# Turning the gate's operand by DMA instead of TensorE in the last stage of a hybrid decoder layer

## The chip, the cores and the metric

One Trainium2 chip, eight cores, one program on each; every core works on one of eight prompts and on 16 of the 128 sample sequences, and no core sends anything to another. The metric is the time of one execution on the device in microseconds, that of the slowest core, and the median of several runs.

## The reference

One layer: a norm, one input projection that feeds a gated recurrence and a causal convolution, an output projection, a feed-forward block, and at the end a gated per-layer embedding and the final norm. The change touches only the last lines:

```
def _rmsnorm(x, g):
    return x * rsqrt(mean(x * x, axis=-1) + EPS) * g

h = h + (silu(xn2 @ w_ffn_gate) * (xn2 @ w_ffn_up)) @ w_ffn_down
gate = sigmoid(_rmsnorm(h, norm_ple) @ w_ple_gate)
h = h + gate * (p_l @ w_ple_proj)
y = _rmsnorm(h, norm_final)
```

Per core there are 2048 prompt tokens and 64 sample tokens; the model width is 1024, the feed-forward width 2816, the embedding 256.

## The kernel before

The prompt is cut into 16 tiles of 128 tokens (0 to 15); the 64 sample tokens are "tile 16". The order of each engine's work is written out by hand, one function for each engine (`sync` for SP's DMA queue, `pool` for GpSimd, `pe` for TensorE, `act` for ScalarE, `dve` for VectorE); an engine takes its instructions in that order, and the lines `e.wait_ge(*W(name, i))` make it wait for a signal of another. The last stage, from about 675 us of the span on, runs over the tiles, tokens on the partitions:

- SP loads the residual `hd` of a tile (`load_hd`, four buffers), and stores the result `yp`; the load for tile i + 4 follows the store of tile i.
- TensorE: `down(i, half)` (L1153), 22 matmuls for each half of the columns, one PSUM bank each; `turn3(i)` (L1174) turns the normed tile `xn3` in eight 128x128 blocks against an identity; `gate_half(i, half)` (L1181), eight matmuls with `wpg` on the turned tile `xn3T` and two with `wpp` on the embedding. In the loop (L1219) the gates run two tiles behind: down(i, 0), gates(i - 2), down(i, 1), turn3(i - 1).
- VectorE: `h2` adds a down half to `hd`; `x3_turned` (L2130) copies the turned tile out of PSUM and multiplies it with the norm's weights, which lie one for each partition there; `gated` multiplies the sigmoid with the embedding's projection, `h3` adds it, `out_y` (L2152) is the final norm: one instruction that multiplies with the token's factor and the weights `gfin`.
- ScalarE: `h2_norm` (L1634) sums the squares of `hd` and, when GpSimd has made the factor, writes the scaled tile `xn3` as bf16; `gate` is the sigmoid, `h3_square` the squares for the final norm.
- GpSimd: `rstd(n, i)` makes the factor of a tile in two small instructions (L520, and the power L522), and it issues the loads of the embedding tiles.

The sample tile goes through the stage feature-major: `sum_S`, `mean_S`, `rs_S`, `spread_S` and `scaled_S` sum its squares on TensorE, make the factor on VectorE and GpSimd, spread it on TensorE, and multiply. With n = 2 this is the norm ahead of the gate, with n = 3 the final norm, which ends the program together with tile 15.

Of the kernel before, what the change touches and what calls it, by code (L numbers as in the profile page):

```python
# [111 lines left out]
def build_once(counts, places, places_t):  # L112
# [21 lines left out]
    vecs = din("vecs", [128, 64])  # L134
    convw = din("convw", [128, 4 * 31])
    convp = din("convp", [128, 4 * 4 * 8])
    nfin = din("nfin", [1, D])
    yp = dout("yp", [2048, D]); ys = dout("ys", [128, 8 * TS])
    shp = dout("shp", [4, 128, 128]); scp = dout("scp", [30, 512])
    shs = dout("shs", [NSEQ, 4, 128, 128]); scs = dout("scs", [NSEQ, 30, 512])  # L140
# [180 lines left out]
    def sync(e):  # L321
# [149 lines left out]
        def load_hd(i):  # L471
            if i < 4:
                e.wait_ge(*W("ff_ps1", NU - 1))
                for s in (range(3) if i == 0 else ()):
                    e.wait_ge(C.of("h1_out%d" % s), C.last("h1_out%d" % s))
            else:
                e.wait_ge(*W("y", i - 4))
            e.dma_start(out=hd[i % 4][:, 0:512] if i == 16 else hd[i % 4][:], in_=h1sT if i == 16 else h1s[tok(i), :]).then_inc(*Dm("hd_in%d" % (i % 4), i))

        for i in range(4):  # L480
            load_hd(i)
        for i in range(15):
# [212 lines left out]
    def pe(e):  # L695
# [485 lines left out]
        def gate_half(i, half):  # L1181
            bk = bank(("pg", i, half), "sig", i, half)
            if i == 0:
                e.wait_ge(*W("w_pg%d" % half))
            e.wait_ge(*W("xn3T", i))
            for k in range(8):
                ins = e.matmul(bk[:], lhsT=xn3T[:, i % 2, k, :], rhs=wpg[:, half, k, :], start=(k == 0), stop=(k == 7))  # L1187
            ins.then_inc(*N("pg_ps", i, half))
            B.drop(("pg", i, half))
            bk = bank(("pp", i, half), "prod", i, half)  # L1190
            if i == 0:
                e.wait_ge(*W("w_pp"))
# [26 lines left out]
        for i in range(15):  # L1219
            down(i, 0)  # L1220
            if i >= 2:
                gates(i - 2)
            down(i, 1)
            if i:
                turn3(i - 1)
        down(15, 0)
        gates(13)
        down_S()
        turn3(14)
        down(15, 1)  # L1230
        sum_S(2)
        gate_half(14, 0)
# [10 lines left out]
    def act(e):  # L1243
# [35 lines left out]
        def sq_S(n):  # L1279

            if n == 1:
                k = XTOK_AT[("x2T", 16)]
                e.wait_ge(*W("h1", 16, 1))
                e.wait_ge(*W(XTOK[k - 2][0] + "_ps", XTOK[k - 2][1]))
            elif n == 2:
                e.wait_ge(*W("h2", 16, 1))
                e.wait_ge(*W("x3T_ps", 14))
            else:
                e.wait_ge(*W("h3", 16))
                e.wait_ge(*W("xn3T", 16))  # L1290
            a(squares_S(n), h16(16) if n == 1 else hd[0][:, 0:512], AF.Square).then_inc(*N("sq16", n))
# [342 lines left out]
        def h2_norm(i):  # L1634
            r = rows(i)
            x = xn3[i % 2][:r, :]
            e.wait_ge(*W("h2", i, 1))
            if i >= 2:
                e.wait_ge(*W("x3T_ps", i - 2))
            a(x, hd[i % 4][:r, :], AF.Square, accum_out=ss[:r, 2, i:i + 1]).then_inc(*N("ss2", i))  # L1640
            e.wait_ge(*W("rs2", i))
            e.wait_ge(*W("ss2", i))
            a(x, hd[i % 4][:r, :], AF.Copy, ss[:r, 2, i:i + 1]).then_inc(*N("xn3", i))

        def gate(i, halves=(0, 1)):
            r = rows(i)
# [20 lines left out]
        e.wait_ge(*W("y_out1", 13))  # L1667
        a(yb[:, 1, 0:512], B.at(("pg", 16, 0))[:], AF.Sigmoid).then_inc(*N("sig", 16, 1))
        h3_square(14)
        sq_S(3)  # L1670
        gate(15, (0,))
        gate(15, (1,))
        h3_square(15)

# [1 line left out]
    def dve(e):  # L1676
# [453 lines left out]
        def x3_turned(i):  # L2130
            r = rows(i)
            e.wait_ge(*W("x3T_ps", i))
            if i >= 2:
                e.wait_ge(*W("pg_ps", i - 2, 1))
            e.tensor_tensor(out=xn3T[:, i % 2, :, :r], in0=P.at(("x3T", i))[:, 0:8 * r].rearrange("p (k t) -> p k t", t=r),
                            in1=vec[:, 16:24].unsqueeze(2).to_broadcast([128, 8, r]), op=ALU.mult).then_inc(*N("xn3T", i))

        def gated(i, halves=(0, 1)):
            r = rows(i)
# [18 lines left out]
            e.scalar_tensor_tensor(out=yb[:r, i % 3, :], in0=hd[i % 4][:r, :], scalar=ss[:r, 3, i:i + 1], in1=gfin[:r, :], op0=ALU.mult, op1=ALU.mult).then_inc(*N("y", i))  # L2158

        for i in range(15):  # L2160
            h2(i, 0)
            if i >= 2:
                gated(i - 2)
                h3(i - 2)
            h2(i, 1)
            if i:
                x3_turned(i - 1)
            if i >= 2:
                out_y(i - 2)
        h_ = hd[0][:, 0:512]  # L2170
        h2(15, 0)
        gated(13)
        h3(13)
        e.wait_ge(*W("dn_ps", 16, 1))
        e.wait_ge(*W("hd_in0", 16))
        e.tensor_tensor(out=h_, in0=h_, in1=B.at(("dn", 16, 0))[:], op=ALU.add).then_inc(*N("h2", 16, 1))
        x3_turned(14)
        out_y(13)
        h2(15, 1)
        mean_S(2)  # L2180
        e.wait_ge(*W("h2", 16, 1))
        gain_S(2)
        e.wait_ge(*W("pg_ps", 14, 1))
        scaled_S(2, xn3T[:, 0, :, :TS]).then_inc(*N("xn3T", 16))
        C.also(("n16", 2), "xn3T", 16)
        gated(14, (0,))
        gated(14, (1,))
        x3_turned(15)
        h3(14)
        e.wait_ge(*W("pp_ps", 16, 1))  # L2190
        e.wait_ge(*W("sig", 16, 1))
# [2 lines left out]
        e.wait_ge(*W("sq16", 2))  # L2194
        e.wait_ge(*W("gn16", 2))
        e.tensor_tensor(out=h_, in0=h_, in1=yb[:, 1, 0:512], op=ALU.add).then_inc(*N("h3", 16))
        out_y(14)
        gain_S(3)
        for half in range(2):
            sl = slice(512 * half, 512 * half + 512)  # L2200
            gated(15, (half,))
            e.wait_ge(*W("prod", 15, half))
            if half == 0:
                e.wait_ge(*W("xn3", 15))
                e.tensor_tensor(out=hd[3][:, sl], in0=hd[3][:, sl], in1=yb[:, 0, sl], op=ALU.add).then_inc(*N("h3", 15, 0))
# [85 lines left out]
```

## Time and profile before

| what | value |
|---|---|
| median of 3 runs (lowest to highest) | 927.41 us (926.63 to 930.39) |
| the profiled execution | 925.66 us |
| its span, first to last instruction, core 5 | 924.0 us |
| spans of the eight cores | 920.2 to 924.0 us |
| busy: TensorE, VectorE, ScalarE, GpSimd | 96%, 47%, 41%, 18% of the span |
| share of the chain of waits | TensorE 80%, VectorE 7%, ScalarE 4%, DMA 2% |
| SP's DMA queue | 40409 packets, 68.33 MB |

The profile shows one execution on its slowest core. PE is TensorE, PEld its weight loads, DVE VectorE, ACT ScalarE, POOL GpSimd, SP the queue that issues most DMAs. A row of a timeline has the start, the duration, the engine, the line and what is written from what; in brackets, how long the engine was idle before and who released it. Matmuls overlap, so a row's duration in the timeline is longer than the step from one to the next; the chain of waits shows the steps.

### The profile page before, as it was taken

Reading aid. Unit: us, or ns where it says so; the run is one execution under the profiler, and the core shown is the slowest. Engines: PE = TensorE matmul, PEld = TensorE weight load, DVE = VectorE, ACT = ScalarE, POOL = GpSimd, SP = SyncE. Lnnn points to the kernel's source line nnn. Section 1 sums busy time; section 2 is a strip of 40 time slices with the busy share of each in tenths; the row PEclk is TensorE's granted clock in tenths of the full one; section 3 lists DMA queues with packets and bytes.
Section 4 is the critical chain, followed back from the end, with each engine's and each line's share of the span. In section 5 each row is a group of like instructions: output and inputs, shape, how many; then the busy total and the mean of one; then the engine's idle time right before and its main releaser. Section 6 shows DMA issues by size and latency. Waiting matters only on the chain.

```text
span 924.0 us, 17029 instructions; the slowest of 8 cores (920.2 to 924.0 us)
## 1 busy us (share of the span) xinstructions
PE 886.1 (96%) x5791; PEld 460.4 (50%) x5791; DVE 436.1 (47%) x670; ACT 383.1 (41%) x679; POOL 163.1 (18%) x289
## 2 busy tenths in 40 slices
PE   3999999999999999999999999999999999999995
PEld 2454455445455544444764645646454444444463
DVE  3375587487566754597322211212213444444445
ACT  2674766685475556545321211111123333333323
POOL 6413103101300311232110000100011122121112
PEclk9998999999999999999999999999999999999998
DMA  9966637506667683953099860410641232332311
GB/s 184 157 158 143 108 70 227 163 13 167 184 79 167 167 225 101 192 149 92 13 146 168 120 92 1 63 30 1 91 103 32 68 97 71 75 95 52 97 61 58
DMA packets 70124, 98.81 MB, mean 107 GB/s; under 512 B 4363, under 2 KB 53131, under 8 KB 70025
## 3 DMA queue, kind: packets, MB, share of 16 engines
q1 hardware_dynamic: 40409, 68.33, 26.6%
q0 software_dynamic: 29632, 29.40, 23.1%
q8 instruction: 50, 0.82, 0.4%
q14 instruction: 33, 0.27, 0.1%
HBM read 100.83 MB, written 27.13 MB: 138 GB/s over the span
## 4 chain that ended last, share of the span: by engine, by line
PE 80%; DVE 7%; issue 5%; ACT 4%; DMA 2%; POOL 1%; DVEq 0%; ACTq 0%; SPq 0%; POOLq 0%
PE pg L879 31%; PE pg L1161 16%; PE pg L735 10%; PE pg L1187 6%; PE pg L852 4%; PE pg L767 3%; PE pg L1195 1%; PE pt L717 1%; DMA hist<-sc 1%; DVE L L1757 1%; PE pg L733 1%; PE pt L1178 1%; DMA hst<-xp 1%; ACT V L1246 1%; ACT L L1247 1%
## 5 line engine op out<-in xcount | busy, mean ns | idle before, releaser
L879 PE MATMUL pg<-xn2T,slot 128*128 128x512 bf16 (+1 forms) x1600 | 289.3, 342 | 0.0
L879 PEld LDWEIGHTS pg<-xn2T,slot 128*128 128x128 bf16 x1600 | 155.3, 98 | 128.9 <-issue 3.8
L1991 DVE TENSOR_TENSOR hid<-hid,pg 128x512 bf16<-128x512 bf16 (+1 forms) x110 | 65.3, 594 | 207.7 <-PE pg L879 202.2
L1161 PE MATMUL pg<-wdn,hid 128*128 128x512 bf16 x704 | 156.7, 379 | 0.0
L1246 ACT ACTIVATE hid<-pg 128x512 bf16<-128x512 f32 (+1 forms) x110 | 57.3, 521 | 220.9 <-PE pg L879 220.9
L1161 PEld LDWEIGHTS pg<-wdn,hid 128*128 128x128 bf16 x704 | 68.3, 98 | 79.3
L520 POOL TENSOR_SCALAR ss<-ss 128x1 f32<-128x1 f32 (+1 forms) x65 | 23.8, 366 | 376.1 <-ACT junk L1246 195.3
L735 PE MATMUL pg<-xnT_odd,win 128*128 128x512 bf16 x256 | 60.6, 392 | 2.6 <-DVE xnT_odd L1682 1.6
L2128 DVE TENSOR_TENSOR hd<-hd,pg 128x512 f32<-128x512 f32 x32 | 22.0, 688 | 82.3 <-PE pg L1161 82.3
L735 PE MATMUL pg<-xnT_even,win 128*128 128x512 bf16 x256 | 59.1, 388 | 1.9 <-DVE xnT_even L1682 1.5
L1187 PE MATMUL pg<-wpgs,xn3T 128*128 128x512 bf16 x256 | 60.5, 379 | 0.0
L852 PE MATMUL pg<-wout,cat 128*128 128x512 bf16 x256 | 56.4, 379 | 0.0
L2144 DVE TENSOR_TENSOR yb<-yb,pg 128x512 f32<-128x512 f32 x32 | 21.9, 687 | 44.4 <-ACT yb L1246 44.4
L735 PEld LDWEIGHTS pg<-xnT_odd,win 128*128 128x128 bf16 x256 | 24.9, 100 | 34.7 <-issue 9.1
L735 PEld LDWEIGHTS pg<-xnT_even,win 128*128 128x128 bf16 x256 | 25.0, 100 | 33.1 <-issue 5.9
L1246 ACT ACTIVATE yb<-pg 128x512 f32<-128x512 f32 x33 | 19.6, 596 | 50.7 <-PE pg L1187 48.3
L1187 PEld LDWEIGHTS pg<-wpgs,xn3T 128*128 128x128 bf16 x256 | 24.8, 98 | 29.6
L852 PEld LDWEIGHTS pg<-wout,cat 128*128 128x128 bf16 x256 | 24.8, 98 | 28.9
L522 POOL TENSOR_TENSOR ss<-ss,mhalf 128x1 f32<-128x1 f32 (+1 forms) x65 | 36.7, 564 | 10.0 <-POOL ss L520 0.8
L1246 ACT ACTIVATE xn<-hd 128x1024 bf16<-128x1024 f32 x16 | 16.9, 1057 | 46.9 <-DVE hd L2128 46.9
L717 PE MATMUL pt<-ident_b,xtok 128*128 128x128 bf16 (+1 forms) x264 | 20.7, 229 | 14.0 <-DVE xtok L1841 12.9
L1246 ACT ACTIVATE ybj<-hd 128x1024 bf16<-128x1024 f32 x16 | 16.9, 1056 | 36.1 <-DVE hd L2150 32.6
(254 smaller groups left out, 1118.7 us busy)
## 6 DMA issues: line engine op xcount, KB each, us to landing
u<-uds SPq DMA_DIRECT2D x64, 135.0 KB, 3.5
hst<-xp SPq DMA_DIRECT2D x16, 512.0 KB, 7.2
h1s<-hst SPq DMA_DIRECT2D x16, 512.0 KB, 3.8
hd<-h1s SPq DMA_DIRECT2D x16, 512.0 KB, 5.7
yp<-yb SPq DMA_DIRECT2D x15, 512.0 KB, 3.8
xst<-xp SPq DMA_DIRECT2D x11, 512.0 KB, 6.7
win<-w_in POOLq DMA_DIRECT2D x5, 1024.0 KB, 24.6
slot<-wg POOLq DMA_DIRECT2D x5, 1024.0 KB, 13.1
```

Of the source, the lines that this page charges most:

```text
L520: e.tensor_scalar(out=ss[:r, n, i:i + 1], in0=ss[:r, n, i:i + 1], scalar1=1.0 / D, scalar2=EPS, op0=ALU.mult, op1=ALU.add).then_inc(*N("ms ...
L522: e.tensor_tensor(out=ss[:r, n, i:i + 1], in0=ss[:r, n, i:i + 1], in1=mhalf[:r, 0:1], op=ALU.pow).then_inc(*N("rs%d" % n, i))
L717: ins = e.transpose(out=pk[:, k * r:(k + 1) * r], in_=xtok[:r, at_, k * 128:(k + 1) * 128], identity=ident_b[:r, :r])
L735: ins = e.matmul(bk[:], lhsT=w[:, k, 128 * n:128 * n + 128], rhs=xnT_of(g)[:, k, :], start=(k == 0), stop=(k == 7))
L767: ins = e.matmul(bk[32 * b:32 * b + 32, :], lhsT=diag[:, c, 8 * b + m, :], rhs=u4[:, c % 2, b, 4 * m:4 * m + 512], start=(m == 0), stop=(m ...
L852: ins = e.matmul(bk[:], lhsT=lhs, rhs=wout[:, half, k, :], start=(k == 0), stop=(k == 7))
L879: ins = e.matmul(bk[:, :cn], lhsT=w[:, k, 128 * n:128 * n + 128], rhs=xn2T[min(col, 3)][:, k, c0 - 512 * min(col, 3):c0 - 512 * min(col, 3 ...
L1161: ins = e.matmul(bk[:], lhsT=hid[:, k, tok(i)], rhs=wd[:, k, 512 * half:512 * half + 512], start=(k == 0), stop=(k == 21))
L1187: ins = e.matmul(bk[:], lhsT=xn3T[:, i % 2, k, :], rhs=wpg[:, half, k, :], start=(k == 0), stop=(k == 7))
L1246: return e.activation(out=out, in_=in_, func=func, scale=scale, **more)
L1991: e.tensor_tensor(out=h_, in0=h_, in1=B.at(("ff", k_, 1))[:, :cn], op=ALU.mult).then_inc(*N("hid", k_))
L2128: e.tensor_tensor(out=hd[i % 4][:r, sl], in0=hd[i % 4][:r, sl], in1=B.at(("dn", i, half))[:r, :], op=ALU.add).then_inc(*N("h2", i, half))
```

## The change

The norm's weights now lie along the free dimension (`gple`, a copy of `norm_ple` for each partition, loaded by SP). VectorE's `h2_norm` multiplies `hd` with the token's factor and the weights in one instruction and writes `xn3`; ScalarE keeps only the squares. For tiles 0 to 14 SP turns `xn3` into `xn3T` with a transposing DMA (`turn_x3`), and the gate's matmuls wait for that DMA; tile 15 is still turned by TensorE, and a plain copy takes it out of PSUM. At the end, `out_y(14)` moves behind `mean_S(3)`, `gain_S(3)` behind the first half of tile 15, and on ScalarE the first sigmoid of tile 15 ahead of the squares of the samples.

```diff
@@ SP
+        def turn_x3(i):
+            e.wait_ge(*W("xn3", i))
+            if i >= 2:
+                e.wait_ge(*W("pg_ps", i - 2, 1))
+            e.dma_start_transpose(out=xn3T[:, i % 2, :, :], in_=xn3[i % 2][:]).then_inc(*Dm("x_in%d" % (i % 2), "x3", i))
-        for i in range(4):
-            load_hd(i)
+        load_hd(0)
+        load_hd(1)
+        e.dma_start(out=gple[:], in_=nple.partition_broadcast(128)).then_inc(*Dm("gfin"))
+        load_hd(2)
+        load_hd(3)
+        turn_x3(0)
+        turn_x3(1)
         for i in range(15):
...
             if i + 4 < NT:
                 load_hd(i + 4)
+            if i + 2 < 15:
+                turn_x3(i + 2)
@@ TensorE
-            e.wait_ge(*W("xn3T", i))
+            e.wait_ge(*(W("xn3T", i) if i == 15 else W("x_in%d" % (i % 2), "x3", i)))
...
             down(i, 1)
-            if i:
-                turn3(i - 1)
...
         down_S()
-        turn3(14)
         down(15, 1)
@@ ScalarE
-                e.wait_ge(*W("x3T_ps", 14))
+                e.wait_ge(*W("x_in0", "x3", 14))
...
-            a(x, hd[i % 4][:r, :], AF.Copy, ss[:r, 2, i:i + 1]).then_inc(*N("xn3", i))
...
         h3_square(14)
+        gate(15, (0,))
         sq_S(3)
-        gate(15, (0,))
         gate(15, (1,))
@@ VectorE
+        def h2_norm(i):
+            e.wait_ge(*W("rs2", i))
+            e.wait_ge(*W("ss2", i))
+            e.wait_ge(*W("h2", i, 1))
+            if i == 0:
+                e.wait_ge(*W("gfin"))
+            e.scalar_tensor_tensor(out=xn3[i % 2][:], in0=hd[i % 4][:], scalar=ss[:, 2, i:i + 1], in1=gple[:], op0=ALU.mult, op1=ALU.mult).then_inc(*N("xn3", i))
...
         for i in range(15):
+            if i:
+                h2_norm(i - 1)
             h2(i, 0)
...
             h2(i, 1)
-            if i:
-                x3_turned(i - 1)
             if i >= 2:
                 out_y(i - 2)
...
-        out_y(14)
-        gain_S(3)
         for half in range(2):
             gated(15, (half,))
...
             if half == 0:
...
+                gain_S(3)
...
         mean_S(3)
+        out_y(14)
         scaled_S(3, per_feature(yb[:, 1, 0:512])).then_inc(*N("y", 16))
```

The order of SP's queue in the stage, before (`hd_122` to `hd_125` are the four buffers of `hd`):

```order
L478 DMA hd_125<-h1s 128x1024 [waits s_ff_ps1]
L484 DMA yp<-yb 128x1024 [waits s_y]
L478 DMA hd_122<-h1s 128x1024 [waits s_y]
L484 DMA yp<-yb 128x1024 [waits s_y]
L478 DMA hd_123<-h1s 128x1024 [waits s_y]
```

and with the change (`xn_0_128` and `xn_1_129` are the two buffers of `xn3`):

```order
L490 DMA gple<-nple 128x1024
L479 DMA hd_124<-h1s 128x1024 [waits s_ff_ps1]
L479 DMA hd_125<-h1s 128x1024 [waits s_ff_ps1]
L486 DMA_TRANSPOSE xn3T<-xn_0_128 128x8x128 [waits s_xn3]
L486 DMA_TRANSPOSE xn3T<-xn_1_129 128x8x128 [waits s_xn3]
L497 DMA yp<-yb 128x1024 [waits s_y]
L479 DMA hd_122<-h1s 128x1024 [waits s_y]
L486 DMA_TRANSPOSE xn3T<-xn_0_128 128x8x128 [waits s_xn3,s_pg_ps]
L497 DMA yp<-yb 128x1024 [waits s_y]
L479 DMA hd_123<-h1s 128x1024 [waits s_y]
L486 DMA_TRANSPOSE xn3T<-xn_1_129 128x8x128 [waits s_xn3,s_pg_ps]
```

One transposing DMA per tile has come in behind the load of `hd`, and it waits for the normed tile and for the gate that last read its target.

VectorE over one tile in the middle of the loop, before:

```order
L2128 TENSOR_TENSOR hd_124<-hd_124,pg 128x512
L2144 TENSOR_TENSOR yb<-yb,pg 128x512 x2
L2150 TENSOR_TENSOR hd_122<-hd_122,yb 128x1024
L2128 TENSOR_TENSOR hd_124<-hd_124,pg 128x512
L2135 TENSOR_TENSOR xn3T<-pt,vec 128x1024
L2158 SCALAR_TENSOR_TENSOR yb<-hd_122,ss,gfin 128x1024
```

and with the change:

```order
L2146 SCALAR_TENSOR_TENSOR xn_1_129<-hd_123,ss,gple 128x1024
L2137 TENSOR_TENSOR hd_124<-hd_124,pg 128x512
L2159 TENSOR_TENSOR yb<-yb,pg 128x512 x2
L2165 TENSOR_TENSOR hd_122<-hd_122,yb 128x1024
L2137 TENSOR_TENSOR hd_124<-hd_124,pg 128x512
L2173 SCALAR_TENSOR_TENSOR yb<-hd_122,ss,gfin 128x1024
```

The copy of the turned tile out of PSUM is gone from between the second `h2` and the final norm, and the norm of the tile before stands ahead of the first `h2`.

VectorE from tile 14's last sum to the end, before:

```order
L2158 SCALAR_TENSOR_TENSOR yb<-hd_124,ss,gfin 128x1024 [waits s_h3,s_rs3]
L1719 TENSOR_TENSOR hd_122<-hd_122,vec 128x512 [waits s_samples_act]
L2144 TENSOR_TENSOR yb<-yb,pg 128x512 [waits s_pp_ps,s_sig]
L2205 TENSOR_TENSOR hd_125<-hd_125,yb 128x512 [waits s_prod,s_xn3]
L2207 TENSOR_TENSOR hd_125<-hd_125,yb 128x512 [waits s_prod]
L1710 TENSOR_SCALAR ss<-pg 64x1 [waits s_samples_pe]
L1726 TENSOR_TENSOR yb<-hd_122,pg 128x512 [waits s_h3,s_samples_pe,s_samples_dve]
```

and with the change:

```order
L2159 TENSOR_TENSOR yb<-yb,pg 128x512 [waits s_pp_ps,s_sig]
L2219 TENSOR_TENSOR hd_125<-hd_125,yb 128x512 [waits s_prod,s_xn3]
L1728 TENSOR_TENSOR hd_122<-hd_122,vec 128x512 [waits s_samples_act]
L2159 TENSOR_TENSOR yb<-yb,pg 128x512 [waits s_pp_ps,s_sig]
L2222 TENSOR_TENSOR hd_125<-hd_125,yb 128x512 [waits s_prod]
L1719 TENSOR_SCALAR ss<-pg 64x1 [waits s_samples_pe]
L2173 SCALAR_TENSOR_TENSOR yb<-hd_124,ss,gfin 128x1024 [waits s_h3,s_rs3]
L1735 TENSOR_TENSOR yb<-hd_122,pg 128x512 [waits s_h3,s_samples_pe,s_samples_dve]
```

The final norm of tile 14 stood first and now stands between `mean_S(3)` (the 64x1 row) and `scaled_S(3)`, and the samples' gain has gone behind the first sum of tile 15.

## Rows read from the trace of the kernel before

**Rows 1.** One stretch of the stage: busy time of each engine, granted clock, DMA share.

```profile
704.00:718.00 14.00, 14.00 (x72) 6.60 (x71) 6.30 (x7) 4.38 (x8) 2.76 (x5) 1.00 0.30 81
```

**Rows 2.** Chain of waits, one period: start, us, what.

```profile
708.67 0.45 PE pt L1178 x8
709.12 4.75 PE pg L1161 x22
713.87 1.73 PE pg L1187 x8
715.59 0.43 PE pg L1195 x2
...
722.93 0.45 PE pt L1178 x8
```

**Rows 3.** All instructions of the turning line: count, ns, first and last start.

```profile
L1178 PE MATMUL pt<-ident_b,xn x128: 219/219/220, 694.2 to 905.8; 128*128 128x128 bf16 x128
```

**Rows 4.** Groups of instructions, 690 to 924: busy us, mean ns, idle before.

```profile
L2135 DVE TENSOR_TENSOR xn3T<-pt,vec 128x1024 bf16<-128x1024 bf16 x16 | 19.5, 1218 | 0.0
L2158 DVE SCALAR_TENSOR_TENSOR yb<-hd,ss,gfin 128x1024 f32<-128x1024 f32 x15 | 19.1, 1277 | 0.9 <-POOL ss L522 0.9
...
L1246 ACT ACTIVATE xn<-hd,ss 128x1024 bf16<-128x1024 f32 x15 | 17.2, 1148 | 28.2 <-POOL ss L522 28.2
```

**Rows 5.** Timeline, tile 0's norm and its first gate.

```profile
687.19 0.18 POOL L520 TENSOR_SCALAR ss<-ss 128x1 f32<-128x1 f32 x1 [9.04 <-ACT xn L1246]
687.52 0.57 POOL L522 TENSOR_TENSOR ss<-ss,mhalf 128x1 f32<-128x1 f32 x1
688.24 1.15 ACT L1246 ACTIVATE xn<-hd,ss 128x1024 bf16<-128x1024 f32 x1 [1.22 <-POOL ss L522]
...
699.44 1.89 PE L1187 MATMUL pg<-wpgs,xn3T 128*128 128x512 bf16 x8
```

**Rows 6.** Timeline, tile 2's norm and tile 0's store.

```profile
710.59 1.27 DVE L2158 SCALAR_TENSOR_TENSOR yb<-hd,ss,gfin 128x1024 f32<-128x1024 f32 x1
710.65 0.19 ACT L1246 ACTIVATION_READ_ACCUMULATOR xn<-hd 128x1 f32 x1
710.99 0.92 POOL L520 TENSOR_SCALAR ss<-ss 128x1 f32<-128x1 f32 x1 [2.33 <-ACT xn L1246]
711.93 0.34 SPq L484 DMA_DIRECT2D yp<-yb  x1
```

**Rows 7.** DMA queues (packets, MB, share) and issues (KB each, us to landing).

```profile
q1 hardware_dynamic: 40409, 68.33, 26.6%
...
hd<-h1s SPq DMA_DIRECT2D x16, 512.0 KB, 5.7
...
xn2T<-x2s SPq DMA_DIRECT2D x4, 512.0 KB, 11.4
...
yp<-yb SPq DMA_DIRECT2D x2, 256.0 KB, 2.4
```

**Rows 8.** Timeline of the tail.

```profile
900.94 0.69 DVE L1719 TENSOR_TENSOR yb<-hd,vec 128x512 f32<-128x512 f32 x1
...
901.07 0.97 POOL L566 TENSOR_TENSOR ss<-ss,mhalf 64x1 f32<-64x1 f32 x1 [6.96 <-DVE ss L1710]
...
910.56 0.19 ACT L1246 ACTIVATION_READ_ACCUMULATOR ybj<-hd 128x1 f32 x1
...
911.96 1.28 DVE L2158 SCALAR_TENSOR_TENSOR yb<-hd,ss,gfin 128x1024 f32<-128x1024 f32 x1 [0.92 <-POOL ss L522]
...
912.72 0.60 ACT L1246 ACTIVATE yb<-pg 128x512 f32<-128x512 f32 x1 [0.41 <-PE pg L1187]
...
913.16 0.69 DVE L1719 TENSOR_TENSOR hd<-hd,vec 128x512 f32<-128x512 f32 x1
...
916.62 0.14 DVE L1710 TENSOR_SCALAR ss<-pg 64x1 f32<-64x1 f32 x1
...
916.91 0.54 POOL L566 TENSOR_TENSOR ss<-ss,mhalf 64x1 f32<-64x1 f32 x1 [5.05 <-DVE ss L1710]
```

More of the change, by code:

```diff
@@ L136, in build_once @@
     convp = din("convp", [128, 4 * 4 * 8])
-    nfin = din("nfin", [1, D])
+    nfin = din("nfin", [1, D]); nple = din("nple", [1, D])
     yp = dout("yp", [2048, D]); ys = dout("ys", [128, 8 * TS])
@@ L233, in build_once @@
     wpp = at("wpps", 99328, [128, 2, D], BF16)
+    gple = at("gple", 103424, [128, D], F32)
     gfin = at("gfin", 107520, [128, D], F32)
@@ L1638, in h2_norm @@
             if i >= 2:
-                e.wait_ge(*W("x3T_ps", i - 2))
+                e.wait_ge(*W("x_in%d" % (i % 2), "x3", i - 2))
             a(x, hd[i % 4][:r, :], AF.Square, accum_out=ss[:r, 2, i:i + 1]).then_inc(*N("ss2", i))
-            e.wait_ge(*W("rs2", i))
-            e.wait_ge(*W("ss2", i))
-            a(x, hd[i % 4][:r, :], AF.Copy, ss[:r, 2, i:i + 1]).then_inc(*N("xn3", i))
         def gate(i, halves=(0, 1)):
@@ L2128, in h2, with x3_turned @@
             e.tensor_tensor(out=hd[i % 4][:r, sl], in0=hd[i % 4][:r, sl], in1=B.at(("dn", i, half))[:r, :], op=ALU.add).then_inc(*N("h2", i, half))
[L2130 to L2136, printed above, removed]
+        def h2_norm(i):
[5 more added lines that the diff above has]
+            e.scalar_tensor_tensor(out=xn3[i % 2][:], in0=hd[i % 4][:], scalar=ss[:, 2, i:i + 1], in1=gple[:], op0=ALU.mult, op1=ALU.mult).then_inc(*N("xn3", i))
+        def x3_turned():
+            e.wait_ge(*W("x3T_ps", 15))
+            e.wait_ge(*W("pg_ps", 13, 1))
+            e.tensor_copy(out=xn3T[:, 1, :, :], in_=P.at(("x3T", 15))[:, 0:1024].rearrange("p (k t) -> p k t", t=128)).then_inc(*N("xn3T", 15))
         def gated(i, halves=(0, 1)):
@@ L2170, in dve @@
         h_ = hd[0][:, 0:512]
+        h2_norm(14)
         h2(15, 0)
@@ L2176, in dve @@
         e.tensor_tensor(out=h_, in0=h_, in1=B.at(("dn", 16, 0))[:], op=ALU.add).then_inc(*N("h2", 16, 1))
-        x3_turned(14)
         out_y(13)
@@ L2182, in dve @@
         gain_S(2)
+        h2_norm(15)
         e.wait_ge(*W("pg_ps", 14, 1))
@@ L2187, in dve @@
         gated(14, (1,))
-        x3_turned(15)
+        x3_turned()
         h3(14)
@@ L2271 @@
     shared = dict(convp=cwp, w_in=f(w_in[0]), w_out=f(w_out[0]), wg=f(w_ffn_gate[0]), wu=f(w_ffn_up[0]), wd=f(w_ffn_down[0]),
-                  wpg=f(w_ple_gate[0]), wpp=f(w_ple_proj[0]), vecs=vecs, convw=cw, nfin=f(norm_final).reshape(1, D))
+                  wpg=f(w_ple_gate[0]), wpp=f(w_ple_proj[0]), vecs=vecs, convw=cw, nfin=f(norm_final).reshape(1, D), nple=f(norm_ple).reshape(1, D))
     in_maps = []
```

## The prediction

> **What bounds the kernel now.** I read the stretches first: in a stretch of 14 us of the last stage (tiles of 128 tokens: down projection, gate, final norm) TensorE is busy all 14.00 us at a granted clock of 1.00, that is its upper level of 2.4 GHz, while VectorE has 6.30, ScalarE 4.38 and the DMA engines a share of 0.30 [rows 1]. So a microsecond taken from TensorE here is a microsecond off the end, and what is put on the others is free until it is late for TensorE. Next the chain of waits, which shows what one period is made of [rows 2]: the eight turning matmuls of one tile 0.45 us, two down halves of 4.75, and two gate halves of 1.73 + 0.43 each, 14.27 together; from one turn to the next the rows give 722.93 - 708.67 = 14.26. No wait stands between them. There are 128 turning matmuls, 8 for each of 16 tiles [rows 3].
>
> **What goes from TensorE.** `turn3` of tiles 0 to 14 is dropped, tile 15 keeps it: 15 x 0.45 = 6.75 us off the path [rows 2, 3]. The period becomes 13.81 us.
>
> **What VectorE and ScalarE exchange.** ScalarE loses its scaling copy, 15 times 1148 ns; VectorE loses the copy out of PSUM with the weights, 1218 ns, and gains `h2_norm`, priced by the final norm's instruction of the same form and size, 1277 ns [rows 4]. VectorE stays near 6.4 us in 13.81, so this costs nothing; TensorE's period covers it, and without that cover it would be 0.06 us per tile. Its place matters more: `h2_norm(i)` now stands ahead of `h2(i+1, 0)` and waits for GpSimd. For tile 0 GpSimd's pair is undisturbed: 0.18 for the first, the power 0.33 after that one's start and 0.57 long, to 688.09 [rows 5]. For tile 2 the sum of squares is read out at 710.65 + 0.19 = 710.84 and GpSimd starts at 710.99; at tile 0's pace its power would end at 711.89. But there its first instruction took 0.92, because VectorE's final norm ran from 710.59 to 711.86: GpSimd came free only at its end [rows 6]. That final norm now starts some 1.1 us earlier, as the PSUM copy ahead of it is gone, so it is over before GpSimd begins. `h2_norm(2)` then runs 712.05 to 713.32, and `h2(3, 0)`, queued behind it, can start only when its down half is done, 708.67 + 4.75 = 713.42 [rows 2]. Nothing is late. If the holding of GpSimd stays, the norm ends 0.75 later, `h2(3, 0)` too, and its bank is wanted a whole period after that: still nothing.
>
> **What the DMA turn must meet.** SP issues the turn after the store of `y` and the load of `hd`, and nothing that is due soon stands behind it: the next store comes a period later. The turn is issued at about 713.45 (SP acts 0.07 us after its release, 711.93 against 711.86 [rows 6]). TensorE wants the tile at gates(2): 708.67 + 4.75 + 4.32 + 4.75 + 4.75 = 727.24 [rows 2]. So it has 13.8 us. If it must wait in SP's queue behind the load of `hd`, issued at about 711.3 now that the final norm is earlier and landing 5.7 us later at 717.0 [rows 7], it has 10.2. Tile 0 is tighter: the norm would run 688.24 to 689.51, the turn is issued at 689.6 and gates(0) begins at 699.44 less one turn, 698.99 [rows 5]: 9.4 us, with no load ahead of it.
>
> The trace has no transposing DMA, so I bound it by landing times [rows 7]. Below: 2.4 us, a store of the same 256 KB in whole rows. Above: 11.4 us, the load of twice the bytes into a feature-major tile in eight pieces per partition. I take 6.2 us: the turned tile has 128 x 8 = 1024 rows of 256 bytes, and SP's queue took 0.266 x 16 x 924 us / 40409 = 97 ns for a packet [rows 7], so 1024 x 97 / 16. This is nearest to what the tile is written as. Even behind the load it lands at 723.2, 4.0 us early; tile 0 lands at 695.8, 3.2 us early. The turn costs nothing on the path. A gain beyond the 6.75 is excluded, as TensorE has no other wait here.
>
> Against this the Trainium skill has a rule: "VectorE: DVE Perf Modes", in the section on the three transpose paths, gives a DMA transpose of 128x128 as 1309 ns against 390 on TensorE, and its rules send a transpose to TensorE where PSUM will do. Here TensorE's eight took 0.45 us of the path [rows 2], far less than eight times that figure. By the page eight blocks in turn would be an estimated 10.5 us by DMA, tile 0 would stop TensorE for 1.1 us, others for up to 0.3, and the sum would be a gain of 4.2 us, not 7.15. "Advanced Engine Details and Errata", section X-Bar Transpose, says the opposite: transposing DMAs as fast as plain ones. No run here shows either.
>
> **Other edits.** `gple`, 512 KB more, is the third load of five at 676; it is wanted at 688.2, and the load after it at 699, against a median landing of 5.7 us for such a load [rows 7]: nothing. ScalarE's square of tile i now waits for the turn of tile i-2, 14 us old by then: nothing. `sq_S(2)` waits for the turn of tile 14; TensorE does down(15, 0), gates(13), down_S and down(15, 1) before it asks for the result, one block more than stands between turn and gate elsewhere: nothing.
>
> **The tail.** In the end VectorE runs the final norm of tile 14 (911.96, 1.28 us) and the sample's gain (913.16, 0.69) ahead of tile 15's products; its `mean_S(3)` starts at 916.62 [rows 8]. Now ScalarE does the sigmoid of tile 15's first half right after the square of tile 14 (910.56 + 0.19), some 910.9 to 911.5. VectorE: product 911.6, sum 912.45, gain 913.15 to 913.85, product 913.85 (the second sigmoid ends at 912.72 + 0.60 = 913.32, in time), sum 914.6 to 915.3, `mean_S(3)` at 915.2: 1.4 us earlier. But the final norm of tile 14 then follows at once, 915.37 to 916.65, and GpSimd, which starts 0.15 after `mean_S`, wants its power in just this time. The trace has that case: behind `mean_S(2)` VectorE's gain ran 900.94 to 901.63 and GpSimd's power took 0.97 instead of 0.54, ending 0.41 after VectorE [rows 8]. So the power ends at 916.65 + 0.41 = 917.06 instead of 917.45, and the tail gains 0.4 us, not 1.4. The bounds are 0 and 1.4; I take 0.4, as the row is of the same two instructions. The late store of tile 14 (issued 916.7) has left the queue before the samples' store at about 919.5, since half of its bytes land in 2.4 us [rows 7].
>
> **Sum.** 6.75 + 0.4 = 7.15 us. The profiled execution took 925.66 us (span 924.0), so it would take 918.5; the median of the runs, 927.41, stands 1.75 above it, and gives 920.3. About 0.5%, 4.6 us, is what a measurement of this kernel can tell from no change.
>
> **Rivals.**
> 1. *GpSimd isn't held in the tail.* It starts before VectorE's norm, and the whole 1.4 us comes: gain 8.15, 919.3. For it: the two start 0.1 us apart; against: the row at 901.07.
> 2. *The turn takes as long as the slowest like load, behind the load of `hd`.* With 11.4 us it lands at 728.4, 1.2 late. A stop at gates(i) gives the next tile that time back (its own turn was already under way), so about every second of the 13 tiles from 2 on stops, 7 x 1.2 = 8.1 us; tile 0 adds 689.6 + 11.4 - 698.99 = 2.0. Loss 10.1 - 7.15 = 3.0: 930.4, within 0.5%. For it: the 11.4 row is the only one that writes a feature-major tile. Against: twice the bytes. The skill's 1309 ns, above, comes out between this and my forecast, at 923.2.
> 3. *Slower: the turn moves in pieces smaller than its rows.* With 128-byte pieces there are 2048 at 97 ns on 16 engines, 12.45 us: it lands at 729.45, 2.2 late, 7 x 2.2 = 15.4 and 3.05 for tile 0, less 7.15: 11.3 us slower, 938.7. The loss outweighs the gain from about 11.0 us per turn and passes 0.5% from 11.6, that is pieces of under about 137 bytes. For it: elements change partition, two bytes each. Against: nothing in the trace shows such pieces in an operation made for it.
>
> **How the numbers follow.** Forecast 0.66, rival 1 0.08 (both faster by over 0.5%: 0.74), rival 2 0.11 (the same), rival 3 0.15 (slower). The range of 8 in 10 goes from 918, somewhat under rival 1, to 926, partway to rival 2: a turn that is late for tile 0 alone (2.0, gain 5.15, 922.3) or by half of rival 2's 10.1 (925.3) lies inside. Left out are rival 3 and the far half of rival 2.
>
> **What would show it.** After: 13.8 us between gates of one tile and the next, with no TensorE wait on the DMA; the chain of waits still TensorE's; landing of the turn below 9 us. In the tail, a GpSimd power stretched to over 1.5 us behind `mean_S(3)` and an end of VectorE 0.4 us nearer to TensorE's last gate. Wrong if TensorE waits at the gate line for the transposing DMA, if the period is over 14.26, or if VectorE's added norm holds up the down halves.

## The result, and the profile after

| what | before | with the change |
|---|---|---|
| median (lowest to highest), 4 runs each | 927.40 us (926.63 to 930.39) | 920.37 us (918.96 to 922.86) |
| ratio to before, 95% interval | | 0.9924 [0.9905, 0.9943] |
| the profiled execution, its span | 925.66, 924.0 us (core 5) | 918.96, 917.3 us (core 2) |
| busy: TensorE, VectorE, ScalarE, GpSimd | 886.1, 436.1, 383.1, 163.1 us | 881.3, 439.2, 364.8, 154.5 us |

Medians and ratios, here and below, leave out the executions in which the cores of one die ran several per cent longer at a lower granted clock.

The same stretch of the stage as [rows 1], with the same columns (length, busy time of PE, PEld, DVE, ACT and POOL, granted clock, DMA share, GB/s):

```profile
704.00:718.00 14.00, 14.00 (x67) 6.33 (x66) 6.46 (x7) 3.51 (x7) 2.04 (x5) 1.00 0.34 84
```

TensorE is still busy all the time at the upper level, ScalarE has less. The chain of waits, answering to [rows 2]:

```profile
704.50 9.50 PE pg L1176 x44
714.00 1.73 PE pg L1202 x8
715.73 0.43 PE pg L1210 x2
716.16 1.73 PE pg L1202 x8
717.88 0.43 PE pg L1210 x2
718.32 9.50 PE pg L1176 x44
```

The two down halves now follow each other without a turn between them, and the period is 718.32 - 704.50 = 13.82 us, where it was 14.26. No wait on a DMA stands in it. The line of the transposing DMAs (count, ns that SP spends on one, first and last start; then the time from issue to landing), and SP's queue, answering to [rows 3, 7]:

```profile
L486 SPq DMA_TRANSPOSE xn3T<-xn x15: 1237/1238/1377, 690.8 to 879.9; - x15
...
DMA to landing us min/median/max: 3.0/5.1/6.6
```

```profile
q1 hardware_dynamic: 56393, 72.79, 29.8%
```

A turn lands 3.0 to 6.6 us after its issue, and SP's queue has (56393 - 40409) / 15 = 1066 packets more for each turn (the load of `gple` among them), close to the 1024 rows of 256 bytes that were assumed. Tile 2, answering to [rows 6]:

```profile
710.03 1.28 DVE L2173 SCALAR_TENSOR_TENSOR yb<-hd,ss,gfin 128x1024 f32<-128x1024 f32 x1
...
711.57 0.19 POOL L535 TENSOR_SCALAR ss<-ss 128x1 f32<-128x1 f32 x1 [2.33 <-ACT xn L1258]
...
711.91 0.55 POOL L537 TENSOR_TENSOR ss<-ss,mhalf 128x1 f32<-128x1 f32 x1
712.22 0.37 SPq L479 DMA_DIRECT2D hd<-h1s  x1
...
712.70 1.29 DVE L2146 SCALAR_TENSOR_TENSOR xn<-hd,ss,gple 128x1024 bf16<-128x1024 f32 x1 [1.39 <-POOL ss L537]
...
714.13 1.25 SPq L486 DMA_TRANSPOSE xn3T<-xn  x1
714.17 0.69 DVE L2137 TENSOR_TENSOR hd<-hd,pg 128x512 f32<-128x512 f32 x1 [0.19 <-PE pg L1176]
```

GpSimd's first instruction takes 0.19, not 0.92, as VectorE's final norm is over (711.31) before it begins. The new norm ends at 713.99, and the add behind it, at 714.17, waits for TensorE. The turn is issued at 714.13 and wanted at 727.81.

The tail, answering to [rows 8]. The samples' gate matmuls (the row of 64) start at 900.52 here and at 906.19 before, so 5.67 us lie between the two frames:

```profile
900.52 2.03 PE L1223 MATMUL pg<-xn3T,wpgs 128*128 128x64 bf16 x64 [0.20 <-DVE xn3T L1735]
```

```profile
901.48 0.68 DVE L2151 COPY xn3T<-pt 128x1024 bf16<-128x1024 bf16 x1
```

```profile
904.89 0.60 ACT L1258 ACTIVATE yb<-pg 128x512 f32<-128x512 f32 x1 [0.34 <-PE pg L1202]
...
907.05 0.60 ACT L1258 ACTIVATE yb<-pg 128x512 f32<-128x512 f32 x1 [1.04 <-PE pg L1202]
```

```profile
907.75 0.69 DVE L2159 TENSOR_TENSOR yb<-yb,pg 128x512 f32<-128x512 f32 x1
...
909.15 0.14 DVE L1719 TENSOR_SCALAR ss<-pg 64x1 f32<-64x1 f32 x1
909.22 1.27 DVE L2173 SCALAR_TENSOR_TENSOR yb<-hd,ss,gfin 128x1024 f32<-128x1024 f32 x1
...
909.43 1.46 POOL L581 TENSOR_TENSOR ss<-ss,mhalf 64x1 f32<-64x1 f32 x1 [3.67 <-DVE ss L1719]
...
911.72 0.40 PE L916 MATMUL pg<-dgS,ones_f 64*128 64x64 f32 x2 [3.37 <-POOL dgS L585]
...
912.29 0.69 DVE L1735 TENSOR_TENSOR yb<-hd,pg 128x512 f32<-128x512 f32 x1 [1.81 <-PE pg L916]
912.90 1.41 DVE L2232 SCALAR_TENSOR_TENSOR yb<-hd,ss,gfin 128x512 f32<-128x512 f32 x2
```

`mean_S(3)` starts 8.63 us after the samples' gate (10.43 before). GpSimd's power is 1.46 us long and ends 0.40 after tile 14's norm on VectorE; experiment 7 shows that this norm holds it.

**Where the time went.** From the first add of tile 0 (680.34 before, 681.37 after) to the samples' gate it was 225.85 us and is 219.15: 6.70 less. From there to the end of the span it was 17.81 and is 16.78: 1.03 less. The stage itself began 1.03 us later on this core (over the eight cores of one execution that start differs by up to 3.7 us before), so the two profiled executions differ by 6.70.

### The profile page after: what moved, and what is told of

Same layout as the page of the kernel before. It is cut to its first block, busy times and chain, and to the rows that moved or that the text cites. A ratio compares the mean times of both kernels' runs of the same rounds, so it can differ in the third digit from the quotient of the medians.

```text
span 917.3 us, 16777 instructions; the slowest of 8 cores (914.1 to 917.3 us)
## 1 busy us (share of the span) xinstructions
PE 881.3 (96%) x5671; PEld 454.2 (50%) x5671; DVE 439.2 (48%) x671; ACT 364.8 (40%) x663; POOL 154.5 (17%) x289
## 3 DMA queue, kind: packets, MB, share of 16 engines
q1 hardware_dynamic: 56393, 72.79, 29.8%
## 4 chain that ended last, share of the span: by engine, by line
PE 86%; DVE 4%; issue 3%; ACT 3%; DMA 1%; POOL 1%; DVEq 0%; ACTq 0%; SPq 0%; POOLq 0%
PE pg L894 32%; PE pg L1176 17%; PE pg L750 11%; PE pg L1202 6%; PE pg L867 5%; PE pg L748 4%; PE pg L782 3%; PE pg L1210 1%; PE pt L732 1%; DMA hst<-xp 1%; PE pg L1185 1%; DVE ctmp L2014 1%; ACT V L1258 0%; PE pg L811 0%; ACT junk L1258 0%
## 5 line engine op out<-in xcount | busy, mean ns | idle before, releaser
L1176 PE MATMUL pg<-wdn,hid 128*128 128x512 bf16 x704 | 154.4, 379 | 0.0
L535 POOL TENSOR_SCALAR ss<-ss 128x1 f32<-128x1 f32 (+1 forms) x65 | 13.8, 213 | 381.0 <-ACT junk L1258 197.1
L750 PE MATMUL pg<-xnT_odd,win 128*128 128x512 bf16 x256 | 58.0, 380 | 2.6 <-DVE xnT_odd L1691 1.6
L1766 DVE TENSOR_TENSOR_SCAN L<-mask,L 128x512 f32<-128x512 bf16 x16 | 19.5, 1219 | 27.3 <-ACT L L1259 27.3
```

What stands on the lines that cost most here:

```text
L750: ins = e.matmul(bk[:], lhsT=w[:, k, 128 * n:128 * n + 128], rhs=xnT_of(g)[:, k, :], start=(k == 0), stop=(k == 7))
L1176: ins = e.matmul(bk[:], lhsT=hid[:, k, tok(i)], rhs=wd[:, k, 512 * half:512 * half + 512], start=(k == 0), stop=(k == 21))
```

## The experiments

The theory: the gain is TensorE's turning time and a smaller piece in the tail, and the turn by DMA is free because a whole period covers it. Each time stands with the ratio to the kernel before on the same chip. The table has two lengths of the profiled execution: from tile 0's first add to the samples' gate matmuls on the slowest core, and from there to the end of the span, mean of the eight cores. The runs were spread over several chips, so that times are compared within a chip, or by their ratios.

| kernel | median us | ratio, 95% interval | stage | tail |
|---|---|---|---|---|
| before | 927.40 | | 225.85 | 17.65 |
| the change | 920.37 | 0.9924 [0.9905, 0.9943] | 219.15 | 16.72 |
| the change again | 919.30 | 0.9916 [0.9902, 0.9929] | 219.15 | 16.59 |
| turns alone | 919.55 | 0.9923 [0.9910, 0.9936] | 218.45* | 17.15 |
| tail order alone | 925.90 | 0.9992 [0.9983, 1.0001] | 225.63* | 16.70 |
| norm moved alone | 925.87 | 0.9994 [0.9985, 1.0004] | 225.85 | 16.81 |
| tile 15 by DMA | 919.25 | 0.9925 [0.9913, 0.9937] | 219.15 | 16.67 |
| eight DMAs of one block | 924.04 | 0.9971 [0.9961, 0.9981] | 224.03 | |
| a turn a tile later | 1011.24 | 1.0913 [1.0890, 1.0937] | 311.43 | |
| tile 14's norm last | 920.50 | 0.9928 [0.9914, 0.9941] | | 18.31 |
| factor on VectorE | 918.37 | 0.9910 [0.9898, 0.9923] | | 16.30 |
| factor on VectorE, tile 15 by DMA | 918.64 | 0.9910 [0.9897, 0.9924] | | 16.45 |
| turn ahead of the load | 917.91, one run | | | |

\* Here the first add waited for its load of `hd`, 0.2 to 0.7 us longer, which shortens this length and nothing else.

**1. The turns alone, and the tail's order alone.** The first keeps before's order in the tail; this is its edit against the change. The second is the kernel before with the new order only, the same moves the other way round:

```diff
-        gate(15, (0,))
         sq_S(3)
+        gate(15, (0,))
...
+        out_y(14)
+        gain_S(3)
...
-                gain_S(3)
...
         mean_S(3)
-        out_y(14)
...
```

> The change without its reordering of the tail: tiles 0 to 14 turned by DMA, but the final norm of tile 14 and the samples' gain stand where they stood. Theory (TensorE's 15 turns give 6.75 us, the tail some 1 us): from the first h2 to the samples' gate matmuls 219.1 us as with the whole change (225.85 before); from there to the end of the span 17.3 us (17.81 before, 16.78 with the change), since the plain copy of tile 15 (0.68 us for 1.22) still comes; the time 0.5 us over the change's. Rival (the reordering alone gives the tail's gain): 17.8 for the tail, 1.0 us over. Rival (the turns give less, the tail more): more than 220 us for the first part.

> The kernel before with the reordering of the tail alone, all tiles turned by TensorE. Theory: 225.85 us from the first h2 to the samples' gate matmuls, and a tail of 17.2 us (0.6 less than before), so a ratio of 0.999, no difference that can be measured; GpSimd's power behind mean_S(3) takes 1.4 us, held by the final norm of tile 14. Rival (GpSimd isn't held, the stretched power of the change has another cause): power at 0.55 us and a tail of 16.4.

The turns bring nearly all: the stage is as short as in the change (219.15 on the cores where the first add did not wait for its load). Without the new order GpSimd's power was not held (0.54) but began later. With the order alone it was held, as the theory had it, and its rival falls. Turns alone, then the tail's order alone:

```profile
910.98 0.54 POOL L581 TENSOR_TENSOR ss<-ss,mhalf 64x1 f32<-64x1 f32 x1 [5.05 <-DVE ss L1719]
```

```profile
916.25 1.46 POOL L566 TENSOR_TENSOR ss<-ss,mhalf 64x1 f32<-64x1 f32 x1 [3.27 <-DVE ss L1710]
```

The tails don't add: the order alone takes 0.95 us off (17.65 - 16.70), where 0.6 was expected, the turns alone 0.50, both 0.93 to 1.06. By the rows, most of the 0.50 comes from an operation that the prediction took for equal: tile 15's copy out of PSUM without the weights takes 0.68 us, the multiplication took 1.22, and with the copy `mean_S(3)` starts 10.01 us behind the samples' gate, not 10.43. With the new order the sigmoids wait for TensorE anyway (0.34 and 1.04, above): `mean_S(3)` starts at 8.63 with the long operation (the order alone) as with the short one (the change).

**2. The norm moved alone.** The control for the loop: the norm on VectorE and the new tail, but all tiles turned by TensorE:

```diff
@@ SP
-        turn_x3(0)
-        turn_x3(1)
...
-            if i + 2 < 15:
-                turn_x3(i + 2)
@@ TensorE
             down(i, 1)
+            if i:
+                turn3(i - 1)
...
+        turn3(14)
         down(15, 1)
...
@@ VectorE
             h2(i, 1)
+            if i:
+                x3_turned(i - 1)
...
```

> The change without its transposing DMAs: the norm stays on VectorE with the weights applied ahead, ScalarE stays without its scaling copy, the tail keeps the change's order, but TensorE turns all sixteen tiles as before, and a plain copy takes each out of PSUM. Theory (the gain in the loop is the 15 x 0.45 us that TensorE no longer spends, and nothing of it comes from what ScalarE and VectorE exchange): the period is 14.26 us, from the first add of tile 0 to the samples' gate matmuls it takes 225.8 us as before (the change: 219.15), and only the tail's 0.7 to 1.1 us are left of the gain: 926.0 to 926.6 us, ratio 0.998 to 1.000. Rival (part of the gain is ScalarE's 17 us of copies, or the norm that no longer passes from GpSimd over ScalarE): the stretch is 1 to 3 us shorter than 225.8, and the time 923 to 925 us.

The chain of waits (two turns, a period apart) and the two ends of the stage:

```profile
709.32 0.45 PE pt L1189 x8
...
723.58 0.45 PE pt L1189 x8
```

```profile
680.99 0.69 DVE L2136 TENSOR_TENSOR hd<-hd,pg 128x512 f32<-128x512 f32 x1 [4.29 <-PE pg L1172]
```

```profile
906.84 2.03 PE L1219 MATMUL pg<-xn3T,wpgs 128*128 128x64 bf16 x64 [0.20 <-DVE xn3T L1734]
```

The period is 14.26 and the stage 225.85 us, as before. The exchange between ScalarE and VectorE is worth nothing in the loop, as forecast; the rival falls.

**3. Tile 15 by DMA too.** No turning matmul is left in the stage:

```diff
-            if i + 2 < 15:
+            if i + 2 < 16:
...
-        turn3(15)
...
-        x3_turned()
```

> Tile 15 turned by DMA too. There is less work ahead of its gate: with the change its norm ends at 899.3 of the span and its gate would start at 902.4 without TensorE's turn. Theory (a turn lands 3.0 to 5.1 us after its issue, the queue being empty): it lands at 902.5 to 904.5, TensorE stops for 0.1 to 2.1 us, saves 0.45; the end is 0.3 us earlier to 1.7 us later than with the change, likeliest 0.5 later. Rival (the turn is as good as free wherever it stands): 0.45 us earlier, no stop of TensorE at the gate.

```profile
899.19 1.22 SPq L486 DMA_TRANSPOSE xn3T<-xn  x1
...
902.64 1.89 PE L1202 MATMUL pg<-wpgs,xn3T 128*128 128x512 bf16 x8
```

Theory and rival each missed a half. TensorE shows no wait at tile 15's gate, 3.45 us after the issue: the samples' gate covers the turn, which landed 3.0 us after its issue, with no load ahead of it. Nor is anything gained: the samples' gate now waits 0.65 us for VectorE instead of 0.20 behind the turning matmuls.

**4. Eight DMAs of one block.** The same bytes in eight instructions:

```diff
-            e.dma_start_transpose(out=xn3T[:, i % 2, :, :], in_=xn3[i % 2][:]).then_inc(...)
+            for k in range(8):
+                e.dma_start_transpose(out=xn3T[:, i % 2, k, :], in_=xn3[i % 2][:, 128 * k:128 * k + 128]).then_inc(...)
```

> Each turn cut into eight transposing DMAs of one 128x128 block, the same bytes in the same rows. If SP's 1.24 us for a turn is a cost of each instruction and blocks go one after the other, SP needs 9.9 us for a tile and the last block lands some 13 us after the first issue: tile 0 stops TensorE for about 3.5 us and other tiles are at the edge, 4 to 8 us slower than the change. If 1.24 us is the cost of its bytes or rows, an eighth for each block, the last lands 5 to 6 us after the first issue and the time is that of the change within 1 us.

TensorE's waits (total, times, longest); SP's queue; two stretches around the wait, on the slowest core; and the stretch behind the same wait on core 5:

```profile
PE pg L1203 <- DMA xn3T<-xn: 3.0, 1, 3.0
```

```profile
719.63 10.95 SPq L487 DMA_TRANSPOSE xn3T<-xn  x8
```

```profile
698.00:703.80 5.80, 2.75 (x12) 1.08 (x11) 1.97 (x2) 0.16 (x2) 0.74 (x2) 1.00 0.12 24
703.80:708.00 4.20, 4.16 (x12) 1.59 (x13) 0.19 (x1) 0.60 (x1) 0.00 (x0) 0.59 0.15 31
```

```profile
703.34:707.54 4.20, 4.20 (x20) 1.94 (x21) 0.69 (x1) 0.65 (x2) 0.00 (x0) 1.00 0.14 30
```

SP spends 1.23 us (median) on an instruction of one block, as much as on one of eight, so a turn takes 10.95 us of SP. Only tile 0 is late, once, by 3.04 us, and on the slowest core it pays again: after TensorE had been busy 2.75 of 5.80 us the granted clock was 0.59 over the next 4.20, mostly the lower level of 1.2 GHz, which costs 4.2 x 0.41 = 1.7 us. With 3.04 that is 4.7; the stage is 4.9 longer, and the time 4.5 us above that of the turns alone beside it. Not every core pays twice. Each stops for 2.7 to 3.2 us, but on four of the eight (core 5 with the longest stop among them) the granted clock stayed at 1.00, and their stage is 221.65 to 222.36 us; on the four others it is 223.59 to 225.15. What decides it is not shown.

By the Trainium skill, "VectorE: DVE Perf Modes", the section on the three transpose paths, a 128x128 block costs 1309 ns by DMA. For an instruction of one block the 1.23 us of SP are near it, and the prediction's estimate of 10.5 us for eight is near the 10.95; to its landing one block took longer, 2.4 us (median). For one instruction of eight blocks the measurement decides otherwise: 1.24 us of SP, and 3.0 us to landing when it is alone.

**5. The cover taken away.** The turn of a tile is issued one store later:

```diff
-        turn_x3(1)
...
-            if i + 2 < 15:
-                turn_x3(i + 2)
+            if i + 1 < 15:
+                turn_x3(i + 1)
```

> The change with the cover taken from the transposing DMA: the turn of tile i + 1, not i + 2, is issued behind the store of tile i, so that from its issue to the gate's matmuls there are about 1.9 us and not 13.8. Theory (a turn takes 5.1 us from its issue, as in the change, and costs nothing there only because a whole period lies over it): it is late at the gates of each of tiles 1 to 14, by 5.1 + 0.5 less 1.9, about 3.7 us, and since the store of tile i, which it is queued behind, moves by the same, no tile gets the time back: 14 x 3.7 = 52 us slower than the change, 972 us. A stop of 3.04 us in the eight-blocks variant was followed by 4.2 us at a granted clock of 0.59, that is 1.7 us more; with this at every tile it is 14 x 5.4 = 76, 996 us. So 970 to 998. Rival, as the prediction's second case assumed for late turns: a stop gives the next tile the time back, every second tile stops, and the loss is half, 26 to 38 us: 946 to 958.

```profile
PE pg L1201 <- DMA xn3T<-xn: 62.7, 13, 5.1
```

```profile
794.50 0.38 SPq L479 DMA_DIRECT2D hd<-h1s  x1
795.04 1.49 SPq L486 DMA_TRANSPOSE xn3T<-xn  x1
...
801.62 3.56 PE L1201 MATMUL pg<-wpgs,xn3T 128*128 128x512 bf16 x8 [4.94 <-DMA xn3T<-xn]
```

The theory's mechanism held and its size didn't: 1011 us, where 970 to 998 was expected. Tiles 1 to 13 stop at their gates and none gets the time back, so the rival falls; tile 14's late turn holds TensorE in another place, at the samples' sum, for 2.5 us. The period went to 20.60 us (801.62 - 781.02), 6.8 more, and the stage to 311.43, 92.3 more, of which 62.7 are the stops. In that period some 4.9 is the stop, since directly behind the load a turn took 6.4 us, not 5.1; most of the rest is the lower clock behind it (0.79 granted from 800 to 808, which costs 8 x 0.21 = 1.7). The load landed at 794.50 + 5.5 = 800.0, the turn at 801.44, 1.4 behind it.

**6. The turn ahead of the load.** In the change a turn issued behind a load landed 1.4 us after it, too (tile 2: 712.22 + 5.9 = 718.1, and 714.13 + 5.4 = 719.5); on the profiled core it was 1.4 to 1.6 for ten of twelve tiles, and 2.8 for two. The two neighbours swapped:

```diff
+            if i + 2 < 15:
+                turn_x3(i + 2)
             if i + 4 < NT:
                 load_hd(i + 4)
-            if i + 2 < 15:
-                turn_x3(i + 2)
```

> The change with two neighbours on SP's queue swapped: the turn of tile i + 2 ahead of the load of `hd` for tile i + 4, not behind it. In the change a turn with no load ahead of it landed 3.0 to 3.2 us after its issue (tiles 0 and 1, and tile 15 where it is turned by DMA), and one that was issued 1.9 us behind a load of `hd` landed up to 5.4 us after, 1.4 us behind that load; issued 0.5 us behind the load it took 6.4 us, again 1.4 us behind it. Theory (a turn has to let the load ahead of it in its queue finish, and then needs 1.4 us more): without the load ahead all turns land 3.0 to 3.3 us after issue, and the loads, now behind them, land later after theirs. Rival (the turn and the load only share the DMA engines): the two still overlap, and the turns keep a median of 3.5 to 5 us. No time is expected from it in either case: 918.5 to 921 us, as TensorE waits for no turn.

```profile
DMA to landing us min/median/max: 3.0/3.1/4.7
```

The turns land at 3.1 us (median), at 3.1 to 3.2 on all eight cores, where the change had 3.7 to 5.2 in its first profile and 3.3 to 4.8 in its second: it was the load ahead in the queue. But the loads did not land later: their medians are 3.6 to 4.8 us by core, against 4.4 to 6.2 and 4.2 to 5.7 in the change's two profiles, each on another chip. That half of the expectation missed, and why is open. The one run took 917.91 us, no gain that could be told apart.

**7. The hold in the tail.** Two ways around it, a combination, and the change again, side by side on one chip:

```diff
@@ tile 14's norm last
         mean_S(3)
-        out_y(14)
         scaled_S(3, ...)
+        out_y(14)
@@ factor on VectorE
...
         mean_S(3)
+        e.wait_ge(*W("rs16", 3))
+        e.tensor_scalar(out=dgS[:], in0=ident_f[:TS, :TS], scalar1=ss[:TS, 3, 16:17], ...)
         out_y(14)
```

> The change with one move: VectorE's final norm of tile 14 behind `scaled_S(3)`, so that nothing runs on VectorE while GpSimd makes the samples' last factor. Theory (VectorE's norm holds GpSimd, and that costs the samples' path about 0.9 us in the change): the power behind `mean_S(3)` takes 0.54 us, not 1.46, and `scaled_S(3)` starts 3.1 us less 0.9 to 1.1, that is 2.0 to 2.2 us, behind `mean_S(3)`. The end doesn't gain by it, since the norm, 1.27 us, and tile 14's store now stand ahead of tile 15's last norms: those start 0.3 us later than in the change (4.05 us behind `mean_S(3)`, where the change has 3.75), and the time is 0 to 1.3 us above the change's. Rival (the power is long for another reason, for example the weight of the DMA traffic at that time): it stays at about 1.4 us, and `scaled_S(3)` starts 3.1 us behind `mean_S(3)` as before.

> The change with one move: VectorE waits for GpSimd's power behind `mean_S(3)`, makes the samples' spread matrix itself (some 0.15 us in place of GpSimd's 0.44), and runs tile 14's final norm only then, while TensorE spreads the factor. Theory (the hold is the only thing between the tail's gain and the 1.4 us that the order of the work allows): the power takes 0.54 us, `scaled_S(3)` starts about 2.4 us behind `mean_S(3)` (the change: 3.14), directly at the end of tile 14's norm, and the program ends 0.2 to 0.7 us earlier than the change, too little for the ratio to show: 919.7 to 920.2 us. Rival (the hold only moves to the next factor: GpSimd's pair for tile 15 now meets tile 14's norm): the power is 0.54, `scaled_S(3)` is earlier, but the last norms wait for tile 15's factor and start as late behind `mean_S(3)` as in the change, 3.7 us; the end doesn't move.

> Both candidates for a better version in one: tile 15 turned by DMA too (no turning matmul is left in the stage), and the samples' spread matrix made on VectorE ahead of tile 14's final norm. Theory: the two touch different places and add: TensorE is rid of 0.45 us, but the turn of tile 15 alone ended neither earlier nor later, so 0 to 0.45, and 0.2 to 0.7 from the tail: 919.2 to 920.2 us, ratio 0.990 to 0.993, best of all versions, by less than the interval. Rival (what ends the program is the last store of tile 15, and neither touches what sets it): 920.4, as the change.

> The change itself once more, on the same chip and beside the same runs of the kernel before as the three variants, so that fractions of a microsecond can be read between them. It should repeat: 919 to 922 us, ratio 0.991 to 0.994; the turns land 5.1 us (median) after issue, the power behind `mean_S(3)` takes 1.4 to 1.5 us. If the landing times or the stretched power were chance of one execution, they differ here: that is the rival's reading.

With tile 14's norm last, GpSimd's power:

```profile
909.94 0.54 POOL L581 TENSOR_TENSOR ss<-ss,mhalf 64x1 f32<-64x1 f32 x1 [3.67 <-DVE ss L1719]
```

With the factor on VectorE:

```profile
909.17 0.14 DVE L1721 TENSOR_SCALAR ss<-pg 64x1 f32<-64x1 f32 x1
910.10 0.25 DVE L2227 TENSOR_SCALAR dgS<-ident_f,ss 64x64 f32<-64x64 f32 x1 [0.79 <-POOL ss L581]
...
911.48 0.68 DVE L1737 TENSOR_TENSOR yb<-hd,pg 128x512 f32<-128x512 f32 x1
912.41 1.41 DVE L2236 SCALAR_TENSOR_TENSOR yb<-hd,ss,gfin 128x512 f32<-128x512 f32 x2 [0.26 <-POOL ss L537]
```

```profile
909.46 0.54 POOL L581 TENSOR_TENSOR ss<-ss,mhalf 64x1 f32<-64x1 f32 x1 [3.67 <-DVE ss L1721]
910.65 0.96 POOL L535 TENSOR_SCALAR ss<-ss 128x1 f32<-128x1 f32 x1 [0.65 <-ACT ybj L1260]
```

In both variants the power is back at 0.54, so tile 14's norm is what holds it; in the change again it is 1.46. The Trainium skill, "SBUF — State Buffer", section "SBUF: two separate sides", calls the port pair that VectorE and GpSimd share an exclusive lock, kept for the whole instruction; the rows agree. With tile 14's norm last, `scaled_S(3)` starts 2.23 to 2.49 us behind `mean_S(3)`, a little later than expected, and the end is later, as expected (920.50, the change beside it 919.30). Of the 1.7 us by which the tail is longer, the norm accounts for 0.3, the later start of the last norms; the rest comes behind that start, where tile 14's store now goes out just ahead of the last ones. That this store is the cause is likely but not shown. With the factor on VectorE `scaled_S(3)` starts 2.31 us behind `mean_S(3)` (3.41 in the change again) and the last norms 3.24 (4.01). Theory and rival each had a part: the hold moves to tile 15's factor (0.96 instead of 0.19), and the last norms wait 0.26 us for it, but the tail is 0.3 us shorter. 918.37 against 919.30 is less than the intervals tell apart, as the expectation had it. The combination, expected to be the best of all, is no better. The landing times of the change were partly chance: on the slowest core again 3.5 us (median), not 5.1.

## Why the prediction was right, and which term was off

- **TensorE's turns** [rows 2, 3]: 6.75 us forecast, 6.70 measured. Experiment 2 shows that with the turns kept on TensorE the loop gains nothing.
- **VectorE's norm ahead of the add** [rows 5, 6]: the final norm was over before GpSimd began, and the add behind the new norm waits for TensorE. This held; forecast to start at 712.05, 0.16 us behind the power, the norm started 0.24 behind it.
- **The turn.** Estimated at 6.2 us from 1024 rows at 97 ns: the count of packets was right, the size was twice what a turn takes alone (3.0). Behind the load it was to land 6.2 us after it; it landed 1.4 after. SP's issue, not priced, is 1.24 us. All three sit in the cover, so the conclusion, nothing on the path, held; it would have held for any turn that lands within 9.4 us of its issue.
- **The tail, the term that was mis-sized** [rows 8]: 0.4 us forecast, 1.03 measured (0.93 over eight cores). The hold came as forecast, ending 0.40 behind VectorE where 0.41 was taken. But `mean_S(3)` came 1.80 us earlier (10.43 - 8.63), not 1.4. The first sigmoid left no gap behind the square and started at 904.89 + 5.67 = 910.56 in the frame of before, where the working had 910.9; so VectorE reached the second product at 907.75 + 5.67 = 913.42, not 913.85, just as the second sigmoid ended. The shorter copy of tile 15 has no part in it: with the new order and the long operation (experiment 1) `mean_S(3)` comes as early. And from `mean_S(3)` to the end only 0.77 us were lost (7.38 before, 8.15 after; 0.87 over eight cores), not 1.0: tile 14's norm began 0.07 us behind `mean_S(3)`, not 0.17, and on this core TensorE's last spread took 0.40 at a granted clock of 1.00, where it took 0.66 at about 0.50 before and on the slowest core of the change again. The signs that were named for the tail came out roughly: the power took 1.46 us, not over 1.5.
- **The sum.** 6.70 + 1.03 = 7.73 against 7.15; the medians differ by 7.03 on the first chip and 7.89 on another. That the median fell on 920.37, with 920.3 forecast, is partly luck: the sum was 0.6 short, and the four runs lie between 918.96 and 922.86.
- **Rivals.** The first (GpSimd not held) falls with the power of 1.46. The second and third fall with the landing times: the longest on the profiled core is 6.6, with 9.4 us of cover at the tightest tile. The second one's assumption that a stop is given back to the next tile did not hold in experiment 5, where the turn is queued behind the store that stops with it; for the change's own order it was not tried. That a late turn can cost more than its lateness, through the clock, stood in neither.

## What to carry to other kernels

Where one engine is busy all of a period, work moved off it is worth its time there and no more; a control that moves only the rest (experiment 2) shows this. A transposing DMA is a good place for a turn if a period covers it: one instruction for all blocks, and ahead of the next load in its queue where the cover is short (here it was not, and that brought no time). Before an instruction of VectorE is moved into a gap, look at what GpSimd does in that gap.

## What was not expected of the hardware

- A transposing DMA takes 1.24 us of SP's queue, whether for one block or eight; a plain one took 0.34 [rows 6].
- A turn landed 3.0 to 3.2 us after issue when no load was ahead of it, and mostly 1.4 to 1.6 us behind a load of 512 KB that was. The store of the same 256 KB took 2.4 [rows 7].
- A stop of 3 to 5 us of TensorE cost 1.7 to 1.9 us more afterwards on the slowest cores of experiments 4 and 5, at a granted clock of 0.59 over 4.2 us and 0.79 over 8. On four of the eight cores of experiment 4 a stop as long cost nothing more, the granted clock staying at 1.00.
